# In the first projections V's and the pooled values' weights go ahead of most of mod_w, whose last two thirds are summed at the end

**Profile.** One profiled execution on the slowest core, in us unless ns is written; L12 is line 12 of the kernel. 1 busy time (PEld: TensorE's weight loads), 2 busy tenths in 40 slices (PEclk: granted clock), 3 DMA queues, 4 the chain that ended last, 5 costly groups with the idle time before them and its releaser, 6 DMA issues.

```text
span 1932.4 us, 22457 instructions
## 1 busy us (share of the span) xinstructions
PE 1618.2 (84%) x9405; PEld 1130.5 (59%) x9405; DVE 885.8 (46%) x1306; ACT 559.8 (29%) x955; POOL 219.7 (11%) x186
## 2 busy tenths in 40 slices
PE   2988888999999968878886787659589999999993
PEld 1766556787888746646665566547445555555551
DVE  5653544554355448685767456652621111111112
ACT  2312543443244323375444223132211111111110
POOL 3005001010011122100003212201000000000000
PEclk7888789999999978989987888889799999999996
DMA  9265002213421427101200000003359999999995
GB/s 354 102 262 199 1 9 79 88 38 104 151 90 35 134 82 146 61 1 46 87 1 1 1 2 2 1 1 123 145 208 410 421 420 417 416 411 406 413 408 204
DMA packets 120728, 312.97 MB, mean 162 GB/s; under 512 B 25776, under 2 KB 73904, under 8 KB 92848
## 3 DMA queue, kind: packets, MB, share of 16 engines
q1 hardware_dynamic: 102000, 235.33, 33.0%
q10 hardware_dynamic: 14016, 71.96, 9.2%
q0 software_dynamic: 4608, 4.21, 0.6%
HBM read 305.17 MB, written 18.87 MB: 168 GB/s over the span
## 4 chain that ended last, share of the span: by engine, by line
PE 58%; DVE 17%; DMA 12%; ACT 7%; issue 4%; POOL 2%; SPq 1%; ACTq 0%; DVEq 0%; POOLq 0%
PE bank L146 9%; PE bank L148 9%; PE bank L147 9%; PE bank L2231 9%; DMA weight_ring<-w_up_dram 5%; DMA expert_up<-w_up_dram 5%; PE bank L2180 3%; PE bank L2249 3%; DVE dn_conv L1490 2%; PE bank L1638 1%; PE bank L782 1%; DVE w_lo L350 1%; PE bank L811 1%; DVE dn_c L1775 1%; PE bank L796 1%
## 5 line engine op out<-in xcount | busy, mean ns | idle before, releaser
L2231 PE MATMUL bank<-weight_ring,residual_T 128*64 128x512 f32 x768 | 230.6, 603 | 23.8 <-DMA expert_up<-w_up_dram 8.2
L2231 PEld LDWEIGHTS bank<-weight_ring,residual_T 128*64 128x64 f32 x768 | 76.5, 139 | 150.6 <-issue 148.4
L2467 DVE TENSOR_TENSOR hidden<-hidden,bank 128x256 f32<-128x256 f32 x32 | 13.5, 421 | 301.8 <-ACT hidden L2529 301.8
L146 PE MATMUL bank<-mlp_hT_hi,w_mlp_hi 128*128 128x512 f32 x352 | 138.7, 394 | 9.0 <-DVE mlp_hT_lo L470 8.9
L350 DVE TENSOR_TENSOR w_mlp_lo<-weight_ring,w_mlp_hi 128x1024 fp32r<-128x1024 f32 (+1 forms) x60 | 79.8, 1332 | 128.8 <-ACT w_mlp_hi L343 128.8
L147 PE MATMUL bank<-mlp_hT_lo,w_mlp_hi 128*128 128x512 f32 x352 | 137.9, 392 | 0.0
L148 PE MATMUL bank<-mlp_hT_hi,w_mlp_lo 128*128 128x512 f32 x352 | 137.9, 392 | 0.0
L146 PE MATMUL bank<-hT_hi,w_hi 128*128 128x512 f32 (+2 forms) x272 | 116.2, 427 | 20.5 <-DVE w_lo L350 9.5
L350 DVE TENSOR_TENSOR w_lo<-weight_ring,w_hi 128x1024 fp32r<-128x1024 f32 x60 | 76.0, 1277 | 105.5 <-ACT w_hi L343 105.5
L2249 PE MATMUL bank<-expert_down,hidden 128*64 128x512 f32 x512 | 116.0, 592 | 0.5 <-ACT hidden L2533 0.5
L2231 PE MATMUL bank<-expert_up,residual_T 128*64 128x512 f32 x256 | 115.5, 605 | 0.0
(11 more groups left out here) (427 smaller groups left out, 3297.8 us busy)
## 6 DMA issues: line engine op xcount, KB each, us to landing
expert_down<-w_down_dram ACTq DMA_DIRECT2D x64, 1024.0 KB, 11.4
weight_ring<-w_gate_dram SPq DMA_DIRECT2D x48, 1024.0 KB, 8.4
weight_ring<-w_up_dram SPq DMA_DIRECT2D x48, 1024.0 KB, 18.2
weight_ring<-mod_w_dram SPq DMA_DIRECT2D x12, 2048.0 KB, 10.5
weight_ring<-w_in_dram SPq DMA_DIRECT2D x11, 2048.0 KB, 7.9
weight_ring<-ffn_up_dram SPq DMA_DIRECT2D x20, 1024.0 KB, 7.7
expert_up<-w_gate_dram SPq DMA_DIRECT2D x16, 1024.0 KB, 17.2
expert_up<-w_up_dram SPq DMA_DIRECT2D x16, 1024.0 KB, 22.1
```

What stands on the lines that cost most here:

```text
L146: t.do.matmul(out, lhs[0], rhs[0], start=first, stop=False)
L2231: last = t.do.matmul(bank[half * CAP:(half + 1) * CAP, :], src[:, k, at:at + CAP], sides[half][:, k], start=k == 0, stop=k == DC - 1)
```

**Old kernel.**

- time, median of 3: 1933.98 us (1927.82 to 1937.31)
- the profiled execution's own time: 1934.38 us
- its span: 1932.4 us
- PE busy: 1618.2 us (84%)
- DVE busy: 885.8 us (46%)
- ACT busy: 559.8 us (29%)
- POOL busy: 219.7 us (11%)
- mean DMA rate: 162 GB/s
- chain that ended last: PE, DVE, DMA, ACT: 58%, 17%, 12%, 7%

**Reference program.**

```python
c_act = jax.nn.silu(c)
mod = (c_act @ mod_w[l] + mod_b[l])[:, None, :]            # mod_w: 1024 x 6144
sh1, sc1, g1, sh2, sc2, g2 = jnp.split(mod, 6, axis=-1)
h = _rmsnorm(x, norm1_g[l]) * (1.0 + sc1) + sh1
z = h @ w_in[l]
q, k, v, f_logit, u = jnp.split(z, splits, axis=-1)
log_f = jax.nn.log_sigmoid((f_logit + b_f[l]).astype(jnp.float32))
attn = _fox_attention(q.reshape(hd), k.reshape(hd), v.reshape(hd), log_f)   # uses F = cumsum(log_f)
pool = _multiscale_pool(u, pool_w[l], pool_scale[l])
mixed = jnp.concatenate([attn.astype(x.dtype), pool], axis=-1)
x = x + g1 * (mixed @ w_out[l])
h = _rmsnorm(x, norm2_g[l]) * (1.0 + sc2) + sh2
x = x + g2 * _conv_ffn(h, ffn_up[l], ffn_conv_w[l], ffn_conv_b[l], ffn_down[l])
```

**Patch.** The order of the slabs in the ring changes from mod 0-3, Q, K, mod 4-7, V, mod 8-10, U, mod 11 to mod 0-3, Q, K, V, mod 4-5, U, mod 6-11. The second and third part of mod_w no longer share one accumulator: parts 0 and 1 use the old one, part 2 has a new one in the place of `rms_tmp`. VectorE takes mod slab 4 after the split of piece 5, slab 5 after piece 9, slab 6 after piece 14, slab 7 after piece 15; slab 8 stands between the forget logits' bias and `log_f`, and slabs 9 to 11 behind the copy of F. Both sums over the partitions, `mod1` and `mod2`, stand behind the F products on TensorE, and VectorE reads both out behind slab 11.

```diff
--- before.py
+++ after.py
@@ -161,8 +161,8 @@
 COLUMN = {n: i for i, n in enumerate(BY_COLUMNS)}
 
 
-SLAB_MOD = (0, 1, 2, 3, 6, 7, 8, 9, 11, 12, 13, 15)
-SLAB_Q, SLAB_K, SLAB_V, SLAB_U, SLAB_OUT = 4, 5, 10, 14, 16
+SLAB_MOD = (0, 1, 2, 3, 7, 8, 10, 11, 12, 13, 14, 15)
+SLAB_Q, SLAB_K, SLAB_V, SLAB_U, SLAB_OUT = 4, 5, 6, 9, 16
 SLAB_UP, SLAB_DOWN = (18, 32), (24, 38)
 SLAB_Q2, SLAB_K2, SLAB_V2, SLAB_DN, SLAB_Z, SLAB_OUT2 = 46, 47, 48, 49, 52, 53
 SLAB_N = 55
@@ -192,7 +192,7 @@
     if slab_of_piece(_n):
         LAST_PIECE[slab_of_piece(_n)[0]] = _n
 
-MISC = ("rms0", "mod0", "mod1", "f_turn", "F", "F_row", "mod2",
+MISC = ("rms0", "mod0", "f_turn", "F", "F_row", "mod1", "mod2",
         "rms1", "rms2", "rms3", *(f"norm{n}" for n in range(8)), "attended", "gate_turn", "dn_norm0",
         "dn_norm1", "dn_norm2", "gate_sum", *(f"dn_norm{n}" for n in range(3, 8)), "rms4", "router")
 
@@ -501,7 +501,7 @@
         self.hT = m.split("hT", 6144, DC)
         self.tmp = shaped(m.place("rms_tmp", 14336, 4 * T), 4, T)
         m.pool_w = shaped(m.place("pool_w", 25600, 4 * P), 4, P)
-        self.mod_acc = m.place("mod_acc", 16384, MOD_W)
+        self.mod_acc = [m.place(f"mod_acc{i}", at, MOD_W) for i, at in enumerate((16384, 14336))]
         self.qT = shaped(m.place("qT", 18432, 4 * T), 4, T)
         self.kT = shaped(m.place("kT", 20480, 4 * T), 4, T)
         self.vt = shaped(m.place("v", 22528, TT * QW), TT, QW)
@@ -563,8 +563,6 @@
                 piece_by_rows(t, m, n, self.hT, ready, 0)
             else:
                 piece_by_columns(t, m, n, self.hT, ready)
-            if n == PIECE_V:
-                self.sum_modulation(t, 1)
             if n == PIECE_U:
                 bank = misc_begin(t, m, "f_turn")
                 t.wait_ge(m.column_free(PIECE_F), COLUMN[PIECE_F] // 3 + 1)
@@ -583,6 +581,7 @@
             for j in range(i + 1):
                 last = t.do.matmul(bank[0:8, i * P:(i + 1) * P], self.log_f[:, j, :], upto(i, j), start=j == 0, stop=j == i)
         last.then_inc(S["misc_ready"], 1)
+        self.sum_modulation(t, 1)
         self.sum_modulation(t, 2)
 
     def sum_modulation(self, t, part):
@@ -590,7 +589,7 @@
         bank = misc_begin(t, m, f"mod{part}")
         t.wait_ge(S["mod_used"], 4 * part + 4)
         for j in range(16):
-            last = t.do.matmul(bank[:, j:j + 1], self.mod_acc[:, j * P:(j + 1) * P], m.c("ones")[:, 0:1], start=True, stop=True)
+            last = t.do.matmul(bank[:, j:j + 1], self.mod_acc[part // 2][:, j * P:(j + 1) * P], m.c("ones")[:, 0:1], start=True, stop=True)
         last.then_inc(S["misc_ready"], 1)
 
     def modulate(self, v, s):
@@ -600,17 +599,18 @@
         view = self.mod_slab(s)
         v.wait_ge(*m.landed(SLAB_MOD[s]))
         v.wait_ge(S["c_act"], 1)
+        acc = self.mod_acc[part // 2]
         if q == 0:
-            if part:
-                v.wait_ge(S["misc_ready"], MISC.index(f"mod{part - 1}") + 1)
-            v.step(v.do.tensor_scalar(self.mod_acc, view[:, 0, :], m.c_act[:, 0:1], None, ALU.mult))
+            if part == 1:
+                v.wait_ge(S["misc_ready"], MISC.index("mod0") + 1)
+            v.step(v.do.tensor_scalar(acc, view[:, 0, :], m.c_act[:, 0:1], None, ALU.mult))
         else:
             v.wait_ge(S["mod_used"], s)
-            v.step(v.do.scalar_tensor_tensor(out=self.mod_acc, in0=view[:, 0, :], scalar=m.c_act[:, 2 * q:2 * q + 1],
-                                             in1=self.mod_acc, op0=ALU.mult, op1=ALU.add))
+            v.step(v.do.scalar_tensor_tensor(out=acc, in0=view[:, 0, :], scalar=m.c_act[:, 2 * q:2 * q + 1],
+                                             in1=acc, op0=ALU.mult, op1=ALU.add))
         v.settle()
-        v.do.scalar_tensor_tensor(out=self.mod_acc, in0=view[:, 1, :], scalar=m.c_act[:, 2 * q + 1:2 * q + 2],
-                                  in1=self.mod_acc, op0=ALU.mult, op1=ALU.add).then_inc(S["mod_used"], 1)
+        v.do.scalar_tensor_tensor(out=acc, in0=view[:, 1, :], scalar=m.c_act[:, 2 * q + 1:2 * q + 2],
+                                  in1=acc, op0=ALU.mult, op1=ALU.add).then_inc(S["mod_used"], 1)
 
     def keep_modulation(self, v, part):
         m, S = self.m, self.m.sem
@@ -637,7 +637,7 @@
                                   op0=ALU.add, op1=ALU.mult).then_inc(S["gain"], 1)
         v.wait_ge(S["gain"], 1)
         norm_split_vector(v, m, 0, self.tmp, self.hT, self.gain, self.shift)
-        after = {6: (4,), 7: (5, 6, 7), 9: (8,), 10: (9,), 11: (10,), 15: (11,)}
+        after = {5: (4,), 9: (5,), 14: (6,), 15: (7,)}
         for n in range(2, PIECE_OUT):
             split_low(v, m, n)
             if n - 3 == PIECE_V + 3:
@@ -646,16 +646,18 @@
                     v.do.tensor_copy(self.vt[:, i, :], m.rows[i]).then_inc(S["row_even"], 1)
             for s in after.get(n, ()):
                 self.modulate(v, s)
-            if n == 11:
-                self.keep_modulation(v, 1)
         bank = misc_wait(v, m, "f_turn")
         v.do.tensor_tensor(self.y, shaped(bank[:, 0:TT * 8], TT, 8), m.r("b_f").unsqueeze(1).to_broadcast([P, TT, 8]),
                            ALU.add).then_inc(S["misc_free"], 1)
+        self.modulate(v, 8)
         v.wait_ge(S["f_exp"], 1)
         v.do.scalar_tensor_tensor(out=self.log_f, in0=self.y, scalar=0.0, in1=self.a, op0=ALU.min,
                                   op1=ALU.subtract).then_inc(S["log_f"], 1)
         bank = misc_wait(v, m, "F")
         v.do.tensor_copy(m.F, shaped(bank[:, 0:TT * 8], TT, 8)).then_inc(S["misc_free"], 1)
+        for s in range(9, 12):
+            self.modulate(v, s)
+        self.keep_modulation(v, 1)
         self.keep_modulation(v, 2)
 
     def gpsimd(self, g):
```

**Forecast.** Once the products stop near 155 us, mod_w was to set the end: slab 8 and F until 159, slabs 9 to 11 to 179, last sum, attention near 185 instead of 189, 4 us saved: 1929.5 us, range 1921 to 1937.

**Effect.** About level: a run takes 0.27% less time than it did.

The changed kernel took 1927.31 us (median of 20 runs, 1921.78 to 1932.47), the kernel before 1932.58 us (median of 20). The ratio is 0.9973, 95% interval [0.9962, 0.9985]: 0.27% faster, 5.3 us. The profiled execution has a span of 1925.3 us, against 1932.4 us before.

The account below looks back on a forecast made before the run.

Parts of the forecast that it names:

- the products would run without a stop and end near 155 us, 23 us sooner: Projections: with V and U ahead, a piece takes about 5.5 us of TensorE from 91.7 us on, ending near 155 us.
- the end would then be set by mod_w, slab 8 landing near 150 us: Behind U: mod slabs 8 to 10 issued at about 142 us; slab 8 lands near 150, 9 to 11 some 5 us apart.
- slabs 9 to 11 would take 3 x 6.5 = 19.5 us: Behind F: VectorE's two passes a slab, 3.23 us each while GpSimd works, run from 159 to 179 us.
- the last sum would take 4.9 to 7.0 us: Ahead of the attention: TensorE's sum of mod2, 7.0 us at the low clock after TensorE's idling.
- The sum: Ahead of the attention: passes until 179 us plus the mod2 sum, so attention starts near 185 instead of 189, 4 us saved.
- F was to be done at 159 us: Between slab 8 and slabs 9 to 11: slab 8 done near 155 us, F following until 159.
- The branch in which 9 us would be saved: Passes ahead of the attention: if GpSimd's share disturbs VectorE less, 9 us are saved instead of 4.
- The way to the other side: Tail: loads come late, w_out splits queue behind, attention starts 4 us later than before, 1938 us; slower by over 0.5% 0.05.

**Why the prediction was right.**

**The main cause.** The kernel gains 5.1 us ahead of the attention (116.0 us from VectorE's split of the third Q piece, which the change leaves alone and which is the common point of the traces, to the attention's opening, the spread of F over the partitions, against 121.2 us; three profiles each, within 0.3 us), and that accounts for the 5.3 us of the measured time (1927.31 against 1932.58 us, by the interval of the ratio 2.9 to 7.3 us). The accumulation of F, which follows the products of the projections, begins 21.3 us sooner, as V and U no longer wait behind mod slabs; 16.2 us of it are given back because the last third of mod_w is now VectorE's work behind the products and TensorE's sum behind that, ahead of the attention. With the passes over mod slabs 8 to 11 cut to an eighth the opening came 6.6 us sooner; with the loads of the same slabs halved, 0.7 us.

**That the products would run without a stop and end near 155 us, 23 us sooner.** Right: they ended at 155.9 us, 22 us sooner from a common point, with TensorE busy 17.90 of 17.90 us from 126.0 us on; the first F product came 21.3 us sooner. With mod slabs 4 to 7 put ahead of V again, TensorE idled 6.9 us ahead of V and the first F product came 8.7 us later (97.7 against 89.0 us from the common point), so V's place is some 40% of this gain. The rest was not taken apart; it holds U's place and the sum of the second third of mod_w, 3.5 us of TensorE that stood between V's products and now stands behind F.

**That the end would then be set by mod_w, slab 8 landing near 150 us.** The landing is right: 151.3 us, 7.3 us after the last split of U had ended. But it binds by very little. TensorE waited 0.5 to 0.7 us for `log_f`, which stands behind slab 8's passes, in the three profiles of the changed kernel, and 1.8 us in the kernel with twelve extra products behind this place; with half loads slab 8 landed 2.4 us sooner, the wait was gone, and the attention opened 0.7 us sooner. With the pooling postponed the wait was gone too, as the step of `log_f` took 0.19 us instead of 1.27. F then waits for the products in any case. What is left of mod_w behind F sets the end through VectorE's passes and the last sum, not through its loads.

**That slabs 9 to 11 would take 3 x 6.5 = 19.5 us.** This term was sized too high: they took 16.4 us. It took 3.23 us, the time of a pass beside GpSimd, for every pass, but passes took 2.35 to 3.24 us depending on what GpSimd did at the moment. With GpSimd's pooling postponed until VectorE's last pass, all six took 2.35 us, 14.1 us together. The Trainium skill, page "SBUF — State Buffer", section "Who interferes with whom", says that a VectorE instruction with two inputs in SBUF contends with a GpSimd instruction that reads SBUF, and not with a transfer. By that rule the trace agrees: the pass reads the weights and the accumulator, GpSimd's own step took 2.90 and 3.15 us beside it and 1.04 us alone, and the passes were 2.35 us at 381 GB/s of transfers.

**That the last sum would take 4.9 to 7.0 us.** It took 7.0 us, the upper end, in all three profiles of the changed kernel: the clock was at 0.50, behind the small products of F, the sum of the second third of mod_w and a wait of 4.3 to 7.3 us for VectorE. Behind twelve extra products the sum ran at 1.00 and took 3.6 us. The page "TensorE: Matmul & The Clock Gate" of the Trainium skill, section "What's actually happening", has two levels, 1.2 and 2.4 GHz; the granted clocks of 0.50 and 1.00 agree.

**The sum.** The opening was put near 185 us, 4 us sooner than before; it came at 183.3 us, 5.1 us sooner from the common point. The small miss is the sum of larger ones, which partly cancel by luck: the passes were 3.1 us shorter than forecast, but they began about 1 us later (F was to be done at 159 us; counted from the common point and put into the times of the kernel before, it was done at 160.1), and the last sum took its longest, 1 us above the middle of its range. The forecast of 1929.5 us within 1921 to 1937 us, and of a change within 0.5%, held. The branch in which 9 us would be saved, should GpSimd disturb less, did not come about in the changed kernel; ahead of the attention the kernel with the pooling postponed shows it: 112.7 us against 121.2 us, 8.5 us. The way to the other side, an opening later than before, did not come about here; it did with V behind mod slabs 4 to 7 again and the rest kept, where the opening was 3.4 us later than before and the kernel took 1934.68 us, ratio 1.002 [0.9997, 1.0043].

**What could mislead.** The spans of the first two profiles differ by 7.1 us, and 4.7 us of their difference lay in the attention, which the change does not touch. Three profiles of the kernel before show that this stretch takes 127.8 to 134.0 us with the same code, in step with TensorE's granted clock (0.84 and 1.00 in the same 15 us of two of them). That the change makes the shorter times more frequent is not excluded: the changed kernel and its variants took 127.8 to 131.3 us there in eight profiles. The whole time can mislead as well. With the passes cut to an eighth the kernel took 1912.71 us (4 runs), some 8 us less than its earlier opening explains. In its profile 6.1 us of the gain over the changed kernel lie in the second block (627.9 against 634.0 us), a stretch that took 627.2 to 637.4 us in three profiles of the changed kernel itself; the rest is left open. With the loads halved the kernel took 1922.21 us though its attention opened only 0.7 us sooner, but there the intervals overlap.

**What to carry to other kernels.**

Work that only a later stage wants gains little by going to the end of a stage if the next stage waits for it: 21 us of earlier products became 5 us, since the deferred third of mod_w has to be passed over and summed before the attention may use its bank. Before deferring, add up the engine's passes behind the last product and ask whether their loads or the passes themselves bind; here it was the passes, slowed by a GpSimd job that the change had pulled beside them. And compare two traces from a common point stage by stage, for two profiles of one kernel can differ by 6 us in a single stretch.

**What the hardware showed that was not expected.**

The attention's opening, 16 matmul records with an 8-row stationary matrix, ran at a granted clock of 0.50 for its whole 14 us, although TensorE was busy 13.99 us of them. So it was in ten of the eleven profiles of this case; in the eleventh, directly behind a sum at 1.00, it still had 0.53 and took 13.2 us. A clock raised by work ahead of it was lost within this stretch.

GpSimd's smallest steps lose the most, measured by their own length, beside VectorE's passes: a copy of 128x4 took 2.25 us beside a pass and 0.18 us once the passes were over, where a step of 128x511 took 2.90 us instead of 1.04. The long copy ended at 161.99 us, just after the pass that had begun at 159.41 us and taken 2.52 us. GpSimd's timeline there:

```profile
158.49 0.19 POOL L676 COPY pool_sum<-pool_sum 128x2 f32<-128x2 f32 x1
...
159.74 2.25 POOL L676 COPY pool_sum<-pool_sum 128x4 f32<-128x4 f32 x1
...
168.39 2.90 POOL L675 TENSOR_TENSOR pool_sum<-pool_u 128x511 f32<-128x511 f32 x1
...
177.90 0.18 POOL L676 COPY pool_sum<-pool_sum 128x4 f32<-128x4 f32 x1
```
